# Weights of a mixture of experts: one load of 2 MiB per chunk in place of two of 1 MiB

## The chip, the cores and the metric

The kernel runs on one core of a Trainium2 chip. The metric is the device time of one execution in microseconds, as a median of several runs. One further execution was profiled; its rows are what is read here.

## The reference

Two transformer-like blocks run one after the other on 256 tokens of width 1024, in float32. The change touches one layer of the first block, a mixture of 8 experts with the two best taken per token:

```python
def moe_swiglu(u, w_router, wg, wu, wd):
    xf = u.reshape(bsz * seq, d)                      # 256 x 1024
    logits = (xf @ w_router).astype(F32)
    vals, idx = lax.top_k(logits, TOP_K_EXPERTS)      # 2 of 8
    w = jax.nn.softmax(vals, axis=-1)
    gate = jnp.sum(jax.nn.one_hot(idx, N_EXPERTS) * w[..., None], axis=1)
    for e in range(N_EXPERTS):
        y = y + gate[:, e:e + 1] * ((silu(xf @ wg[e]) * (xf @ wu[e])) @ wd[e])   # 1024 -> 3584 -> 1024
```

The rest (attention with selected keys, a dense feed-forward layer, an mLSTM mixer with a Fourier branch, a second mixture of 16 smaller experts) is not changed.

## The kernel before

All weights stream through a ring in SBUF of six slots with 16 KB per partition each (`ring`, `NSLOT`, `SLOT` = 4096 floats). A slot takes 2 MiB. SyncE (the `sync` block, queue SPq) issues nearly all loads in one fixed order; ahead of each it waits until TensorE has done with the slot's last content.

The first mixture (`first_mixture`, `mix[0]`, tag `m1`) works on a list of tiles. A tile is one expert with up to 96 of the tokens that chose it; the expert's number is read from a table made on the chip. Tiles with more than 80 tokens come first and use 96 columns (`wide`), the others 80 (`M.few`). Each tile runs over 7 chunks of 512 hidden columns (`CH`), and a chunk has three weights of 2 MiB: gate, up and down, each with a slot of its own (`M.slots`). Per chunk TensorE does

- gate: 8 row blocks `k`, each times the tile's inputs `M.xg`, into bank 0; then ScalarE takes silu of it
- up: the first three of four column groups for all `k`, then, after a wait for silu, the fourth for all `k`; VectorE multiplies with silu into `M.hidden`
- down: four groups `f` of hidden rows, added into banks 2 and 3 over all chunks

All these products are recorded at L754. Each float32 product gives two records of TensorE, so a chunk has 384 of them and a tile 2688. Between two tiles TensorE gathers the next tile's inputs (L740), turns the sums (L807) and scatters them to tokens (L813).

There is one set of weights in SBUF: the gate of chunk c + 1 goes into the slot that chunk c has used, while TensorE works on up and down of chunk c. The load is cut in two halves of 1 MiB with 8 KB per partition: for gate and up the halves are `k` 0 to 3 and 4 to 7, for down `f` 0, 1 and 2, 3. Each half has its own landing semaphore (`M.land[0..5]`), is waited for just before its first product, and is loaded again when its last product is done (`granule`, `granule_used`; the counts `M.g`, `M.u`, `M.dn` rise by two per chunk). As the fourth column group of up comes last, `M.u` rises for both halves near the end of up. SyncE goes through the six halves in order. The first chunk of the first tile is loaded ahead of the mixture.

Weights outside this mixture are loaded in whole slots, 16 KB per partition.

Of the kernel before, what the change touches and what calls it, by code (L numbers as in the profile page):

```python
# [26 lines left out]
E1 = 8  # L27
F1 = 3584
E2 = 16
F2 = 512  # L30
# [9 lines left out]
SLOT = 4096  # L40
# [40 lines left out]
def program(nc, A, out):  # L81
    with ExitStack() as ctx:
# [9 lines left out]
        ring = sb("ring", [P, NSLOT, SLOT])  # L92
        pack = sb("pack", [P, NPACK])
        posi = sb("posi", [P, T], I32)
# [132 lines left out]
                self.clA, self.clV = sem(f"{tag}_cleared_low"), sem(f"{tag}_cleared_high")  # L227
                self.ytA, self.ytV, self.tr = sem(f"{tag}_sums_low"), sem(f"{tag}_sums_high"), sem(f"{tag}_transposed")

        mix = [Mix("m1", E1, F1, 96, 6, posi[:, 0:64], 80), Mix("m2", E2, F2, 64, 6, posi[:, 64:192], 0)]  # L230
        by_token = sq.rearrange("p a n -> p (a n)").rearrange("p (t n) -> p t n", t=NT)
        res = sem("results")
        act_took = sem("act_took"); dve_took = sem("dve_took")
# [37 lines left out]
        place, freed = {}, {}  # L271
# [208 lines left out]
        def _(pe):  # L480
# [264 lines left out]
            def first_mixture():  # L745
                M = mix[0]
                N, CH = M.N, M.CH
                wg, wu = (slot_view(M.slots[r], KT, 512) for r in range(2))
                wd = slot_view(M.slots[2], 4, D)

                def block(out, w, x, c0, **kw):

                    for hc in range(2):
                        mm = pe.matmul(out(HD * hc), w[:, c0 + HD * hc:c0 + HD * hc + HD], x, skip_group_check=True, **kw)  # L754
                    return mm

                pe.wait_ge(M.sel, 1)
                pe.wait_ge(*mark["byt"][-1])
                gather(M)
                pe.wait_ge(s_zero, 1)  # L760
                pe.wait_ge(s_grt, 2)
                pe.wait_ge(s_tab, 1)
                def tile(q, W):
                    pe.wait_ge(M.xgA, q + 1)
                    pe.wait_ge(M.xgV, q + 1)
                    pe.wait_ge(M.clA, q + 1)
                    pe.wait_ge(M.clV, q + 1)
                    pe.matmul(psum[:, 1, 511:512], zeros[:], zeros[:, 0:1], start=True, stop=True, skip_group_check=True)
                    with pe.Fori(0, CH) as c:
                        n = q * CH + c  # L770
                        for k in range(KT):
                            if k % 4 == 0:
                                pe.wait_ge(M.land[k // 4], n * 16 + 16)
                            for f in range(4):
                                mm = block(lambda r: psum[r:r + HD, 0, N * f:N * f + W], wg[:, k, :], M.xg[:, k, 0:W], P * f,
                                           start=(k == 0 and f == 0), stop=(k == KT - 1))
                            if k % 4 == 3:
                                mm.then_inc(M.g, 1)
                        for k in range(KT):
                            if k % 4 == 0:  # L780
                                pe.wait_ge(M.land[2 + k // 4], n * 16 + 16)
                            for f in range(3):
                                mm = block(lambda r: psum[r:r + HD, 1, N * f:N * f + W], wu[:, k, :], M.xg[:, k, 0:W], P * f,
                                           start=(k == 0 and f == 0), stop=(k == KT - 1))
                        mm.then_inc(M.ua, 1)
                        pe.wait_ge(M.sg, n + 1)
                        for k in range(KT):
                            mm = block(lambda r: psum[r:r + HD, 0, 4 * N:4 * N + W], wu[:, k, :], M.xg[:, k, 0:W], P * 3,
                                       start=(k == 0), stop=(k == KT - 1))
                            if k % 4 == 3:  # L790
                                mm.then_inc(M.u, 1)
                        for f in range(4):
                            if f in (0, 3):
                                pe.wait_ge(M.hid, n * 2 + (1 if f == 0 else 2))
                            if f % 2 == 0:
                                pe.wait_ge(M.land[4 + f // 2], n * 16 + 16)
                            for k in range(KT):
                                mm = block(lambda r: psum[r:r + HD, 2 + k // 4, N * (k % 4):N * (k % 4) + W], wd[:, f, :],
                                           M.hidden[:, 0, N * f:N * f + W], P * k, start=False, stop=False)
                            if f % 2:  # L800
                                mm.then_inc(M.dn, 1)
                    pe.wait_ge(M.sel, q + 2)
                    gather(M)
                    pe.wait_ge(M.ytA, q + 1)
                    pe.wait_ge(M.ytV, q + 1)
                    for k in range(KT):
                        mm = pe.transpose(psum[0:N, 2 + k // 4, P * (k % 4):P * (k % 4) + P], M.sums[:, k, :], ident)  # L807
                    mm.then_inc(M.tr, 1)
                    pe.wait_ge(M.yA, q + 1)
                    pe.wait_ge(M.yV, q + 1)  # L810
                    pe.wait_ge(M.selg, q + 1)
                    for k in range(KT):
                        mm = pe.matmul(psum[:, 4 + k // 2, T * (k % 2):T * (k % 2) + T], rows_by_slot[0:N, P * k:P * k + P],  # L813
                                       M.selG[0:N, :], start=False, stop=False, skip_group_check=True)
                        if k in (1, 3, 5):
                            mm.then_inc(s_sumb, 1)
                    mm.then_inc(M.s, 1)

                last = pe.value_load(M.tab[0:1, TABLE:TABLE + 1], min_val=0, max_val=TABLE - 2)
                wide = pe.value_load(M.tab[0:1, TABLE + 1:TABLE + 2], min_val=1, max_val=TABLE - 2)  # L820
                with pe.Fori(0, wide) as q:
                    tile(q, N)
                with pe.Fori(wide, last + 1) as q:
                    tile(q, M.few)
# [77 lines left out]
            for p in range(FIRST // 2):  # L902
                keep_busy(3 - 2 * p)
                w = [chunk(f"ada0.{2 * p + i}") for i in range(2)]
                b, copied = open_job(pe, "mrow", "A")
                for k in range(KT // 2):
                    for i in range(2):
                        for half in range(2):
                            r, kk = 64 * i + 32 * half, k + KT // 2 * half
# [23 lines left out]
            w = chunk("win.3")  # L933
# [3 lines left out]
            w = chunk("win.4")  # L937
# [3 lines left out]
            w = chunk("win.0")  # L941
# [5 lines left out]
            w = chunk("win.1")  # L947
# [5 lines left out]
            w = chunk("win.2")  # L953
# [16 lines left out]
            for n in range(2):  # L970
                w = chunk(f"wout.{n}")
                for i in range(2):
# [3 lines left out]
                    if 2 * n + i:  # L976
                        c = 6 + 2 * n + i
# [41 lines left out]
            w = chunk("wkv.0")  # L1019
# [3 lines left out]
            w = chunk("wkv.1")  # L1023
# [3 lines left out]
            w = chunk("wkv.2")  # L1027
# [4 lines left out]
            for n, nm in enumerate(("w1k", "w1v")):  # L1032
                w = chunk(nm)
# [1353 lines left out]
        def _(sp):  # L2387
# [15 lines left out]
                load(n)  # L2403
            WEIGHTS = ("moe_w_gate", "moe_w_up", "moe_w_down")

            def granule(e, c, i):

                M = mix[0]
                r, j = i // 2, i % 2
                w = A[WEIGHTS[r]][bass.ds(e, 1)][:, c, :, SLOT // 2 * j:SLOT // 2 * j + SLOT // 2]  # L2410
                dst = ring[:, M.slots[r], SLOT // 2 * j:SLOT // 2 * j + SLOT // 2]
                sp.dma_start(dst, w.rearrange("e p n -> p (e n)")).then_inc(M.land[i], 16)

            def granule_used(q, c, i):

                M = mix[0]
                return (M.g, M.u, M.dn)[i // 2], q * (2 * M.CH) + (2 * c + i % 2 + 1)

            M = mix[0]
            CH = M.CH  # L2420
            for i in range(6):
                if i % 2 == 0:
                    sp.wait_ge(*freed[occupant[M.slots[i // 2]]])
                granule(0, 0, i)
            for n in names[BEFORE_MOE1:AFTER_MOE1]:
                load(n)
            sp.wait_ge(s_tab, 1)
# [1 line left out]
            with sp.Fori(0, last) as q:  # L2429
                e = sp.value_load(M.tab[0:1, bass.ds(q, 1)], min_val=0, max_val=E1 - 1)  # L2430
                for c in range(CH - 1):
                    for i in range(6):
                        sp.wait_ge(*granule_used(q, c, i))
                        granule(e, c + 1, i)
                e = sp.value_load(M.tab[0:1, bass.ds(q + 1, 1)], min_val=0, max_val=E1 - 1)
                for i in range(6):
                    sp.wait_ge(*granule_used(q, CH - 1, i))
                    granule(e, 0, i)
            e = sp.value_load(M.tab[0:1, bass.ds(last, 1)], min_val=0, max_val=E1 - 1)
            for c in range(CH - 1):  # L2440
                for i in range(6):
                    sp.wait_ge(*granule_used(last, c, i))
                    granule(e, c + 1, i)
            for r in range(3):
                occupant[M.slots[r]] = f"first{r}"
                freed[f"first{r}"] = granule_used(last, CH - 1, 2 * r + 1)
            for n in names[AFTER_MOE1:]:
                load(n)

# [150 lines left out]
```

## Time and profile before

| | |
|---|---|
| median of 3 runs | 2075.75 us (2075.08 to 2092.02) |
| profiled execution | 2082.44 us, span 2080.4 us |
| TensorE busy | 1938.5 us (93%) |
| VectorE, ScalarE busy | 572.8 us, 445.3 us |
| mean granted TensorE clock | 0.968 of full speed |
| HBM read | 619.47 MB |

The span is the time from the first to the last instruction of the profiled execution. An engine's busy time counts instructions of its own, not issues of transfers. The share of time in which the 16 DMA engines are busy is shown beside it, and a view by windows tells both for a stretch of the span.

### The profile page before, as it was taken

Reading aid. Unit: us, or ns where it says so; the run is one execution under the profiler, and the core shown is the slowest. Engines: PE = TensorE matmul, PEld = TensorE weight load, DVE = VectorE, ACT = ScalarE, POOL = GpSimd, SP = SyncE. Lnnn points to the kernel's source line nnn. Section 1 sums busy time; section 2 is a strip of 40 time slices with the busy share of each in tenths; the row PEclk is TensorE's granted clock in tenths of the full one; section 3 lists DMA queues with packets and bytes.
Section 4 is the critical chain, followed back from the end, with each engine's and each line's share of the span. In section 5 each row is a group of like instructions: output and inputs, shape, how many; then the busy total and the mean of one; then the engine's idle time right before and its main releaser. Section 6 shows DMA issues by size and latency. Waiting matters only on the chain.

```text
span 2080.4 us, 70905 instructions
## 1 busy us (share of the span) xinstructions
PE 1938.5 (93%) x32806; PEld 1704.7 (82%) x32807; DVE 572.8 (28%) x1309; ACT 445.3 (21%) x886; POOL 24.7 (1%) x44
## 2 busy tenths in 40 slices
PE   7879999999999999999999999999999999778988
PEld 4668888888557899999999999999998787656666
DVE  2687733341452401000010101010104253411222
ACT  3351000042653211111111111111113422311112
POOL 0000000000010000000000000000000000000000
PEclk9999999999899899999999999999999989899999
DMA  9617878734464598998999999999995213385895
GB/s 399 234 64 283 348 312 330 287 121 162 192 247 190 204 384 346 390 391 354 423 398 422 403 422 400 422 399 423 404 423 214 81 42 121 131 354 242 339 411 238
DMA packets 68328, 621.58 MB, mean 299 GB/s; under 512 B 7584, under 2 KB 7840, under 8 KB 8480
## 3 DMA queue, kind: packets, MB, share of 16 engines
q1 hardware_dynamic: 64224, 566.80, 67.2%
q0 software_dynamic: 3456, 50.33, 5.9%
q10 hardware_dynamic: 576, 3.42, 0.4%
q8 instruction: 53, 0.87, 0.2%
q14 instruction: 19, 0.16, 0.0%
HBM read 619.47 MB, written 1.05 MB: 298 GB/s over the span
## 4 chain that ended last, share of the span: by engine, by line
PE 74%; DMA 17%; DVE 4%; ACT 3%; issue 1%; SPq 0%; DVEq 0%; POOL 0%; ACTq 0%; POOLq 0%
PE psum L754 28%; DMA ring<-in_moe_w_up 11%; PE psum L552 9%; DMA ring<-in_w_up 4%; PE psum L836 4%; PE psum L651 4%; PE psum L668 4%; PE psum L677 4%; PE psum L740 2%; PE psum L886 2%; PE psum L507 1%; PE psum L531 1%; PE psum L1272 1%; DMA ring<-in_w_ada.0 1%; PE psum L813 1%
## 5 line engine op out<-in xcount | busy, mean ns | idle before, releaser
L754 PE MATMUL psum<-uT,ring 128*64 128x80 f32 (+1 forms) x14336 | 545.6, 237 | 14.2 <-DMA ring<-in_moe_w_up 11.5
L754 PEld LDWEIGHTS psum<-uT,ring 128*64 128x64 f32 x14336 | 528.6, 137 | 26.9 <-DMA ring<-in_moe_w_up 18.3
L754 PE MATMUL psum<-arena,ring 128*64 128x80 f32 (+1 forms) x7168 | 270.5, 236 | 2.4 <-issue 1.9
L754 PEld LDWEIGHTS psum<-arena,ring 128*64 128x64 f32 x7168 | 264.8, 137 | 2.7 <-issue 2.1
L1859 DVE TENSOR_TENSOR arena<-arena,psum 128x288 f32<-128x288 f32 x56 | 25.4, 454 | 691.0 <-PE psum L754 691.0
L1459 ACT ACTIVATE arena<-psum 128x384 f32<-128x384 f32 x56 | 27.5, 490 | 662.5 <-PE psum L754 662.5
L836 PE MATMUL psum<-ring,uT 128*32 128x128 f32 x3584 | 110.7, 286 | 34.1 <-DMA ring<-in_w_up 19.0
L836 PEld LDWEIGHTS psum<-ring,uT 128*32 128x32 f32 x3584 | 104.8, 115 | 45.9 <-DMA ring<-in_w_up 20.5
L1690 DVE SCALAR_TENSOR_TENSOR arena<-ring,cact,arena 128x512 f32<-128x512 f32 x168 | 126.3, 752 | 5.7
L552 PE MATMUL psum<-uT,ring 128*128 128x256 f32 (+1 forms) x496 | 112.5, 388 | 11.2 <-ACT arena L1355 9.3
L552 PEld LDWEIGHTS psum<-uT,ring 128*128 128x128 f32 (+1 forms) x496 | 94.8, 193 | 27.6 <-issue 8.4
L552 PE MATMUL psum<-arena,ring 128*128 128x256 f32 x384 | 86.0, 386 | 3.3 <-ACT arena L1342 1.9
L552 PEld LDWEIGHTS psum<-arena,ring 128*128 128x128 f32 x384 | 73.7, 193 | 14.0 <-issue 2.0
L668 PE MATMUL psum<-uT,ring 128*128 128x256 f32 x352 | 77.8, 379 | 1.0 <-ACT uT L1342 1.0
L651 PE MATMUL psum<-arena,ring 128*128 128x256 f32 x352 | 78.1, 380 | 0.0
L677 PE MATMUL psum<-uT,ring 128*128 128x256 f32 x352 | 77.8, 379 | 0.0
L668 PEld LDWEIGHTS psum<-uT,ring 128*128 128x128 f32 x352 | 66.8, 190 | 10.8 <-issue 1.8
L651 PEld LDWEIGHTS psum<-arena,ring 128*128 128x128 f32 x352 | 66.7, 190 | 9.8 <-issue 0.8
L677 PEld LDWEIGHTS psum<-uT,ring 128*128 128x128 f32 x352 | 66.9, 190 | 9.1
L1459 ACT ACT_TABLE_LOAD x56 | 71.8, 1283 | 2.0 <-issue 0.4
L886 PE MATMUL psum<-ring,arena 128*32 128x512 f32 x448 | 53.1, 612 | 6.3 <-DMA ring<-in_w_down 6.3
L740 PE MATMUL psum<-score,sq 128*64 128x64 f32 (+1 forms) x1536 | 56.6, 232 | 0.0
(432 smaller groups left out, 1817.1 us busy)
## 6 DMA issues: line engine op xcount, KB each, us to landing
ring<-in_moe_w_gate SPq DMA_DIRECT2D x112, 1024.0 KB, 9.4
ring<-in_moe_w_up SPq DMA_DIRECT2D x112, 1024.0 KB, 9.4
ring<-in_moe_w_down SPq DMA_DIRECT2D x112, 1024.0 KB, 10.6
ring<-in_w_ada.0 SPq DMA_DIRECT2D x12, 2048.0 KB, 17.3
ring<-in_w_ada.1 SPq DMA_DIRECT2D x12, 2048.0 KB, 14.0
ring<-in_w_ada SPq DMA_DIRECT2D x12, 2048.0 KB, 9.2
ring<-in_w_up SPq DMA_DIRECT2D x8, 2048.0 KB, 14.1
ring<-in_w_down SPq DMA_DIRECT2D x8, 2048.0 KB, 11.4
```

What stands on the lines that cost most here:

```text
L507: mm = pe.matmul(psum[32 * x:32 * x + 2, 0, :], c2[:, k, :], ada2_step.w[x][:, k, :], start=(k == 0), stop=(k == KT - 1), skip_group_check ...
L552: mm = pe.matmul(b[0:rows, T * j:T * j + T], wt[:, k, c0 + P * j:c0 + P * j + rows], X[:, k, :], start=(k == 0), stop=(k == kt - 1))
L651: mm = pe.matmul(psum[:, 4 + j // 2, T * (j % 2):T * (j % 2) + T], down.w[:, 2 * (h % 2) + f, P * j:P * j + P], hid[:, h % 2, f, :], start ...
L668: mm = pe.matmul(psum[:, h % 2, T * f:T * f + T], ffn.g[:, k, 256 * (h % 2) + P * f:256 * (h % 2) + P * f + P], X[:, k, :], start=(k == 0) ...
L677: mm = pe.matmul(psum[:, 2 + h % 2, T * f:T * f + T], ffn.u[:, k, 256 * (h % 2) + P * f:256 * (h % 2) + P * f + P], X[:, k, :], start=(k = ...
L740: mm = pe.matmul(psum[HD * hc:HD * hc + HD, M.gbank[k // 4], o:o + N], by_token[:, t, P * k + HD * hc:P * k + HD * hc + HD], M.pick[:, t, ...
L754: mm = pe.matmul(out(HD * hc), w[:, c0 + HD * hc:c0 + HD * hc + HD], x, skip_group_check=True, **kw)
L836: mm = pe.matmul(psum[SUB * f:SUB * f + SUB, r, P * s:P * s + P], M.xg[:, k, SUB * s:SUB * s + SUB], w[3 * s + r][:, k, P * f:P * f + P], ...
L886: mm = pe.matmul(psum[r:r + SUB, 2 + half, :], M.hidden[:, 1, P * s + SUB * f:P * s + SUB * f + SUB], w[3 * s + 2][:, f, 512 * half:512 * ...
L1459: act.activation(M.silu[:, 0, :], psum[:, 0, 0:4 * N], ACT.Silu).then_inc(M.sg, 1)
L1690: V(stt(acc, w[:, k, :], cact[:, k:k + 1], acc, ALU.mult, ALU.add), s_acc if k == KT - 1 else None)
L1859: tt(M.hidden[:, 0, 0:3 * N], M.silu[:, 0, 0:3 * N], psum[:, 1, 0:3 * N], ALU.mult).then_inc(M.hid, 1)
```

## The change

Each of gate, up and down is loaded as one piece of 2 MiB, with 16 KB per partition. There are three landing semaphores in place of six. TensorE waits once per weight, ahead of its first product, and SyncE waits until the whole weight has been used (the second count of the chunk) before it loads the next into the slot. The bytes, the products, their order and the slots are the same. The mixture issues 168 loads in place of 336.

```diff
-        mix = [Mix("m1", E1, F1, 96, 6, posi[:, 0:64], 80), Mix("m2", E2, F2, 64, 6, posi[:, 64:192], 0)]
+        mix = [Mix("m1", E1, F1, 96, 3, posi[:, 0:64], 80), Mix("m2", E2, F2, 64, 6, posi[:, 64:192], 0)]
...
-                            if k % 4 == 0:
-                                pe.wait_ge(M.land[k // 4], n * 16 + 16)
+                            if k == 0:
+                                pe.wait_ge(M.land[0], n * 16 + 16)
...
-                            if k % 4 == 0:
-                                pe.wait_ge(M.land[2 + k // 4], n * 16 + 16)
+                            if k == 0:
+                                pe.wait_ge(M.land[1], n * 16 + 16)
...
-                            if f % 2 == 0:
-                                pe.wait_ge(M.land[4 + f // 2], n * 16 + 16)
+                            if f == 0:
+                                pe.wait_ge(M.land[2], n * 16 + 16)
...
-            def granule(e, c, i):
+            def granule(e, c, r):
 
                 M = mix[0]
-                r, j = i // 2, i % 2
-                w = A[WEIGHTS[r]][bass.ds(e, 1)][:, c, :, SLOT // 2 * j:SLOT // 2 * j + SLOT // 2]
-                dst = ring[:, M.slots[r], SLOT // 2 * j:SLOT // 2 * j + SLOT // 2]
-                sp.dma_start(dst, w.rearrange("e p n -> p (e n)")).then_inc(M.land[i], 16)
+                w = A[WEIGHTS[r]][bass.ds(e, 1)][:, c, :, :]
+                sp.dma_start(ring[:, M.slots[r], :], w.rearrange("e p n -> p (e n)")).then_inc(M.land[r], 16)
 
-            def granule_used(q, c, i):
+            def granule_used(q, c, r):
 
                 M = mix[0]
-                return (M.g, M.u, M.dn)[i // 2], q * (2 * M.CH) + (2 * c + i % 2 + 1)
+                return (M.g, M.u, M.dn)[r], q * (2 * M.CH) + (2 * c + 2)
...
-                    for i in range(6):
-                        sp.wait_ge(*granule_used(q, c, i))
-                        granule(e, c + 1, i)
+                    for r in range(3):
+                        sp.wait_ge(*granule_used(q, c, r))
+                        granule(e, c + 1, r)
```

The loops of the last chunk of a tile and of the last tile are changed in the same way.

## Rows read from the trace of the kernel before

**Rows 1.** The page: busy tenths of TensorE and of the DMA engines in 40 slices
```profile
PE   7879999999999999999999999999999999778988
...
DMA  9617878734464598998999999999995213385895
```

**Rows 2.** Windows, L754 alone, eight tiles: stretch, length, busy us (records), clock, DMA share, GB/s
```profile
701.45:812.51 111.06, 111.06 (x2688) 110.88 (x2688) 1.00 0.93 373
820.80:931.83 111.03, 111.03 (x2688) 110.84 (x2688) 1.00 0.93 369
940.11:1041.15 101.04, 96.29 (x2688) 94.03 (x2688) 1.00 0.97 392
1049.60:1147.80 98.20, 95.94 (x2688) 93.86 (x2688) 1.00 0.99 409
1156.22:1254.93 98.71, 96.16 (x2688) 93.96 (x2688) 1.00 1.00 412
1263.31:1362.07 98.76, 96.16 (x2688) 93.96 (x2688) 1.00 1.00 410
1370.46:1468.59 98.13, 95.94 (x2688) 93.90 (x2688) 1.00 1.00 410
1476.98:1575.31 98.33, 96.10 (x2688) 94.00 (x2688) 1.00 1.00 413
```

**Rows 3.** Timeline of TensorE, start of a narrow tile: start us, length us, engine, line, what
```profile
1263.31 9.07 PE L754 MATMUL psum<-uT,ring 128*64 128x80 f32 x256
1272.22 4.60 PE L754 MATMUL psum<-arena,ring 128*64 128x80 f32 x128
1276.64 9.08 PE L754 MATMUL psum<-uT,ring 128*64 128x80 f32 x256
```

**Rows 4.** The chain that ended last, late chunks of a narrow tile: start us, length us, what
```profile
1205.97 11.85 DMA ring<-in_moe_w_up
...
1217.86 3.01 PE psum L754 x80
...
1232.78 3.01 PE psum L754 x80
```

**Rows 5.** Windows, all engines: length, PE, PEld, DVE, ACT, POOL busy, clock, DMA share, GB/s
```profile
24.00:30.00 6.00, 4.46 (x34) 2.43 (x30) 0.17 (x1) 0.60 (x1) 0.00 (x0) 1.00 1.01 431
...
1225.00:1240.00 15.00, 14.25 (x392) 13.60 (x388) 0.71 (x2) 1.77 (x2) 0.00 (x0) 1.00 1.01 421
...
1970.00:1985.00 15.00, 10.78 (x224) 6.86 (x224) 1.77 (x6) 2.26 (x3) 1.05 (x2) 0.89 1.01 433
...
2030.00:2045.00 15.00, 15.00 (x378) 11.64 (x374) 3.87 (x12) 3.03 (x5) 0.00 (x0) 1.00 1.00 425
```

**Rows 6.** Timeline of SyncE's queue: pairs of issues, from the first's start to the second's end
```profile
823.79 2.94 SPq L2412 DMA_DIRECT2D ring<-in_moe_w_gate  x2
830.89 0.99 SPq L2412 DMA_DIRECT2D ring<-in_moe_w_up  x2
834.19 2.97 SPq L2412 DMA_DIRECT2D ring<-in_moe_w_down  x2
...
952.06 4.69 SPq L2412 DMA_DIRECT2D ring<-in_moe_w_down  x2
...
1265.94 2.53 SPq L2412 DMA_DIRECT2D ring<-in_moe_w_gate  x2
1271.87 0.89 SPq L2412 DMA_DIRECT2D ring<-in_moe_w_up  x2
1274.64 2.54 SPq L2412 DMA_DIRECT2D ring<-in_moe_w_down  x2
```

**Rows 7.** The page: loads by tensor, number, KB each, median us from issue to landing
```profile
ring<-in_moe_w_up SPq DMA_DIRECT2D x112, 1024.0 KB, 9.4
...
ring<-in_w_in SPq DMA_DIRECT2D x3, 2048.0 KB, 7.6
...
ring<-in_ffn_w_gate SPq DMA_DIRECT2D x1, 1024.0 KB, 4.7
```

More of the change, by code:

```diff
@@ L2404, in _ @@
             WEIGHTS = ("moe_w_gate", "moe_w_up", "moe_w_down")
-            def granule(e, c, i):
+            def granule(e, c, r):
                 M = mix[0]
-                r, j = i // 2, i % 2
-                w = A[WEIGHTS[r]][bass.ds(e, 1)][:, c, :, SLOT // 2 * j:SLOT // 2 * j + SLOT // 2]
-                dst = ring[:, M.slots[r], SLOT // 2 * j:SLOT // 2 * j + SLOT // 2]
-                sp.dma_start(dst, w.rearrange("e p n -> p (e n)")).then_inc(M.land[i], 16)
-            def granule_used(q, c, i):
+                w = A[WEIGHTS[r]][bass.ds(e, 1)][:, c, :, :]
+                sp.dma_start(ring[:, M.slots[r], :], w.rearrange("e p n -> p (e n)")).then_inc(M.land[r], 16)
+            def granule_used(q, c, r):
                 M = mix[0]
-                return (M.g, M.u, M.dn)[i // 2], q * (2 * M.CH) + (2 * c + i % 2 + 1)
+                return (M.g, M.u, M.dn)[r], q * (2 * M.CH) + (2 * c + 2)
             M = mix[0]
             CH = M.CH
-            for i in range(6):
-                if i % 2 == 0:
-                    sp.wait_ge(*freed[occupant[M.slots[i // 2]]])
-                granule(0, 0, i)
+            for r in range(3):
+                sp.wait_ge(*freed[occupant[M.slots[r]]])
+                granule(0, 0, r)
             for n in names[BEFORE_MOE1:AFTER_MOE1]:
@@ L2431, in _ @@
                 for c in range(CH - 1):
-                    for i in range(6):
-                        sp.wait_ge(*granule_used(q, c, i))
-                        granule(e, c + 1, i)
+                    for r in range(3):
+                        sp.wait_ge(*granule_used(q, c, r))
+                        granule(e, c + 1, r)
                 e = sp.value_load(M.tab[0:1, bass.ds(q + 1, 1)], min_val=0, max_val=E1 - 1)
-                for i in range(6):
-                    sp.wait_ge(*granule_used(q, CH - 1, i))
-                    granule(e, 0, i)
+                for r in range(3):
+                    sp.wait_ge(*granule_used(q, CH - 1, r))
+                    granule(e, 0, r)
             e = sp.value_load(M.tab[0:1, bass.ds(last, 1)], min_val=0, max_val=E1 - 1)
             for c in range(CH - 1):
-                for i in range(6):
-                    sp.wait_ge(*granule_used(last, c, i))
-                    granule(e, c + 1, i)
+                for r in range(3):
+                    sp.wait_ge(*granule_used(last, c, r))
+                    granule(e, c + 1, r)
             for r in range(3):
                 occupant[M.slots[r]] = f"first{r}"
-                freed[f"first{r}"] = granule_used(last, CH - 1, 2 * r + 1)
+                freed[f"first{r}"] = granule_used(last, CH - 1, r)
             for n in names[AFTER_MOE1:]:
```

## The prediction

> **What bounds the kernel now.** Start with the page's busy digits in slices [rows 1]. From about 700 to 1575 us, the stage of the first mixture, TensorE and the DMA engines both stand at 9 tenths, so either could set the pace. The windows by tile of the work list separate them [rows 2]. Eight tiles of seven chunks run there. Two wide tiles (96 columns) take 111.06 and 111.03 us with TensorE busy all of it and the DMA engines at 0.93: they are bound by TensorE, 15.87 us a chunk. Six narrow tiles (80 columns) have the DMA engines at 0.97 to 1.00, and TensorE is idle for 2 to 3 us in each (4.75 in the first). The timeline of TensorE [rows 3] gives the narrow chunk without a wait: the first of a tile runs from 1263.31 to 1276.64, 13.33 us: 8.91 for gate and up, of which gate is about 4.43, and 4.42 for down. The chain of waits [rows 4] shows the later ones: the landing of the second half of up comes round every 14.92 us (1217.86 to 1232.78). Six pieces of 1 MiB in 14.92 us are 6.29 MB, or 421.7 GB/s, the 421 of the window in that stretch [rows 5]. So a narrow tile begins with full buffers at TensorE's pace, falls back to the transfer's pace after three or four chunks, and ends there. What the change is worth is therefore decided in the six narrow tiles, by when each transfer starts, how fast it runs, and how much work is left when the last one lands.
>
> **The wide tiles: nothing.** With whole pieces the next gate is issued when now the second half of gate is, the start of the second of the two issues: 823.79 + 2.94 - 0.33 = 826.40, which is 5.60 us into the tile [rows 6] (0.33 us is one issue, half of what the pairs of up show beyond their gap). A piece of 2 MiB that finds the queue empty lands 7.6 us after its issue [rows 7]: at 13.2, and it is wanted at 15.87. Up is issued at 831.55, 10.75 in, lands at 18.4, wanted at 21.2; down at 836.83, 16.03 in, lands at 23.6, wanted at 26.5. Each has some 2.7 us to spare, and the three take less of the DMA engines than the chunk lasts. Cost: nothing, up to the point at which a piece takes over 10.2 us.
>
> **The narrow tiles: the first load.** By the same reading of rows 6, with the tile's start at 1263.31, gate's second issue starts at 1268.14 (4.83 us in), up's at 1272.43 (9.12), down's at 1276.85 (13.54). The first halves, which now go out at 2.63, 8.56 and 11.33, no longer go early. Gate is the one that matters, as up's halves are both freed in the last quarter of up, half a microsecond apart. Gate of chunk 1 then lands at 4.83 + 7.6 = 12.43, before TensorE wants it at 13.3. Up would land alone at 16.7, but stands behind gate in the queue.
>
> **The rate.** I write S for the time of a 2 MiB piece in a busy queue. No row shows a mixture weight in rows of 16 KB. The nearest are the other loads, all of that form [rows 5]: 431 GB/s in 24 to 30 us, 433 in the second mixture, 425 in another stretch of it, against 421 for the present 8 KB rows. I take 430, S = 4.88 us (2.097 MB / 430); the ends are 4.84 (433) and 4.97 (421.7, no gain). Three pieces are 14.64 us a chunk in place of 14.92, still over TensorE's 13.3, so the pace stays the transfer's. The queue must never run dry for that. A gate that lands is multiplied in 4.43 us, its successor is issued 0.40 us later (4.83 less 4.43), and 7.6 us later it could land: 12.43 us, under 14.64, so 2.2 us of slack, and up and down, issued 0.2 us after their work, have a little more.
>
> **The sum of a narrow tile.** From gate of chunk 1 on, every piece lands S after the one before it. Down of chunk 6, 17 pieces later, lands at 12.43 + 17 x 4.88 = 95.39 us. After that its whole product is still to be done, 4.42 us, and about 0.04 for the wait: 99.85 us. Now the five later narrow tiles take 98.20, 98.71, 98.76, 98.13 and 98.33 us, together 492.1 [rows 2]; five times 99.85 is 499.3, so 7.2 us more. The first narrow tile (101.04 us) has a stop ahead of the end of its chunk 0, by which the second half of down is issued at 952.06 + 4.69 - 0.33 = 956.42, 16.31 in [rows 6]; it lands at 23.9 rather than 22.2, and the tile becomes 99.85 + 1.7 = 101.6, 0.5 more. Where it comes from: before, the last chunk had most of its work done when the last half landed; now 4.42 us of down stand behind the last landing, and the first gate leaves 2.2 us later. The higher rate gives back 17 x 0.09 = 1.5 us a tile. The ends of S move a narrow tile by -0.7 and +1.5 us, all six by -4 and +9.
>
> **Around the tiles: nothing.** Between two tiles TensorE does 8.4 us of gather, turn and scatter. The last down is freed at the end of the tile and has till 8.9 us into the next one and more, so all three slots are full in time; the queue is now just empty there for some 5 us, which the sum has in its 12.43. Waits for silu and the hidden rows stand behind the same products as now. SyncE makes 168 loads in place of 336, in the same order of release (gate, up, down), and nothing else is queued there till the loads after the mixture, which wait for the last gate as now and are wanted over 20 us later. The first three loads come long before the mixture.
>
> **Sum.** 7.2 + 0.5 = 7.7 us on the profiled span of 2080.4, so 2088; this execution took 2082.44 in all and lies 6.7 above the median of the runs shown, 2075.75. On the median: **2084 us** (+0.4%). A measurement of this kernel tells apart about 1%, 21 us.
>
> One ceiling stands beside it: the rates in the rows lie between 421 and 433 GB/s. The Trainium skill, page DMA: Bandwidth & Descriptors, section Specifications, puts the fabric's ceiling at 435 GB/s; by it a piece could not take less than 4.82 us and a narrow tile not less than 98.8, so larger rows could not turn the sign. The trace agrees so far as the highest window shown is 433.
>
> **Rivals.** *Latency takes over (slower).* The slack of 2.2 us is gone if a whole piece that queues behind nothing needs over 9.8 us, for example as its slowest DMA engine decides when 16 KB rows lie next to others. From that point every further microsecond comes in each of six chunks of six tiles, 36 us: with 1 us over, 2075.8 + 8 + 36 = 2120. Against it: the 2 MiB loads that met an empty queue took 7.6, and a loop with two pieces queued at a time is no thinner than that of the loads in 24 to 30 us. For it: no row shows this loop. With 0.4 us over it already passes 1%. *The transfer gains much (faster).* If something were paid anew with each DMA, half as many would save it, up to the bound that TensorE sets: 7 x 13.3 = 93.1 us a narrow tile, some 5.3 below now, 32 in all: 2044. Against it: the DMA engines read 1.01 in the bound stretch [rows 5], so no time between pieces is left to save. The Trainium skill has the rule behind this rival: on the same page, section Anatomy of one DMA, a DMA is fitted as 2.0 us plus its bytes at 436 GB/s, and its rules for kernel authors advise to coalesce small transfers. Paid one after another, that would be 26.4 us a chunk now and 20.4 after; the trace has 14.92, so the fixed part is covered by the pieces in flight. *No gain in rate*, the queue at 421.7 as now: 7.7 + 9 = 17 us more, 2093. *The halves never mattered*: if TensorE caught up within a wait that is there anyway, the time stays at 2076; that needs S of 4.80, 437 GB/s.
>
> **How the numbers follow.** The forecast with S from 4.84 to 4.93: 0.68 (2079 to 2089 and the scatter of a median of few runs); no gain in rate: 0.10; no difference at all: 0.07; latency: 0.12; large gain: 0.03. The first three lie within 1%. Range: 2075 to 2098; the top takes in the case of no gain in rate and the beginning of the latency case. Faster by over 1% 0.03, within 1% 0.85, slower by over 1% 0.12.
>
> **What the profile after would show.** Wide tiles of 111.0 us still, with TensorE busy throughout. Narrow ones of about 99.9 us, in which from chunk 2 on TensorE waits before gate, up and down alike, some 0.45 us each, in a round of 14.6 us; first gate load of a tile 4.8 us after its start; DMA windows of about 430 GB/s. It would be wrong if the round were longer than 14.97 with the DMA share under 1 (latency), or if wide tiles had waits for a DMA. What I can't exclude: the granted clock fell to 0.89 in the window of the second mixture where TensorE was busy 72% of the time [rows 5]; here it stays busy over 90% and I count no fall.

## The result, and the profile after

| | before | after |
|---|---|---|
| median of 17 runs | 2079.96 us | 2096.55 us |
| lowest, highest | 2075.08, 2092.02 us | 2092.83, 2109.14 us |
| profiled execution: time, span | 2082.44, 2080.4 us | 2094.45, 2092.4 us |
| ratio after / before | | 1.0082, 95% interval 1.0067 to 1.0096 |

The changed kernel is 17 us slower, 14 to 20 by the interval. The forecast was slower by 8 us, at 2084, with a range to 2098. Of the absolute miss of 12.6 us, 4.2 come from the median of before, which stood at 2075.75 in the first three runs. The cost of the change itself was forecast at half its size.

The windows by tile, L754 alone, to be set against [rows 2]: stretch, length, busy us of TensorE and of its weight loads (records), clock, DMA share, GB/s.

```profile
699.65:811.30 111.65, 111.53 (x2688) 111.11 (x2688) 1.00 0.93 366
819.58:930.61 111.03, 111.03 (x2688) 110.84 (x2688) 1.00 0.93 370
938.90:1040.73 101.83, 97.37 (x2688) 94.39 (x2688) 1.00 0.95 399
1049.02:1150.73 101.71, 96.94 (x2688) 94.20 (x2688) 1.00 0.95 399
1159.02:1259.99 100.97, 96.93 (x2688) 94.25 (x2688) 1.00 0.95 400
1268.27:1369.76 101.49, 96.88 (x2688) 94.12 (x2688) 1.00 0.95 400
1378.04:1479.59 101.55, 96.90 (x2688) 94.15 (x2688) 1.00 0.95 399
1487.88:1589.76 101.88, 96.88 (x2688) 94.13 (x2688) 1.00 0.95 398
```

Read lengths and DMA share together. The wide tiles are as before to 0.6 us (the first) and 0.0 (the second). The narrow ones are some 3 us longer, and the DMA engines are busy for 0.95 of them instead of 1.00: transfers have become a smaller share of a tile that they still set the pace of. From here on a tile is measured from its first product to the start of the next gather; by that measure, the same for all kernels, the last five narrow tiles averaged 98.62 us before and 101.59 after, and all six together took 594.4 and 609.9 us. In the first narrow tile TensorE also stands still for 0.2 to 2.2 us at a time without a wait that the profile shows, and the tile scatters by several us between kernels (101.3 to 105.7), so averages are of the last five.

The timeline of TensorE in the narrow tile that starts at 1159 (start us, length us; in brackets idle time ahead and its releaser), against [rows 3, 4]:

```profile
1158.95 9.07 PE L754 MATMUL psum<-uT,ring 128*64 128x80 f32 x256
1167.85 4.60 PE L754 MATMUL psum<-arena,ring 128*64 128x80 f32 x128
1172.28 9.30 PE L754 MATMUL psum<-uT,ring 128*64 128x80 f32 x256
1181.92 4.65 PE L754 MATMUL psum<-arena,ring 128*64 128x80 f32 x128 [0.34 <-DVE arena L1861]
1186.72 4.65 PE L754 MATMUL psum<-uT,ring 128*64 128x80 f32 x128 [0.15 <-DMA ring<-in_moe_w_gate]
1191.62 4.65 PE L754 MATMUL psum<-uT,ring 128*64 128x80 f32 x128 [0.26 <-DMA ring<-in_moe_w_up]
1196.61 4.65 PE L754 MATMUL psum<-arena,ring 128*64 128x80 f32 x128 [0.34 <-DVE arena L1861]
...
1250.36 4.65 PE L754 MATMUL psum<-uT,ring 128*64 128x80 f32 x128 [0.25 <-DMA ring<-in_moe_w_up]
1255.34 4.65 PE L754 MATMUL psum<-arena,ring 128*64 128x80 f32 x128 [0.34 <-DVE arena L1861]
1259.79 2.43 PE L740 MATMUL psum<-score,sq 128*64 128x96 f32 x54
```

After one chunk at TensorE's pace each product starts when its weight has landed: up comes round from 1191.62 to 1250.36 in four rounds, 14.69 us each, where it was 14.92 [rows 4]. The wait ahead of down is put down to VectorE's L1861, but down waits for two things, one after the other, VectorE's result and its weight. The landing records have each down landing 4.89 us after its up (1191.58 and 1196.47 here). In the last five narrow tiles all 30 such products start 0.135 to 0.136 us after that landing, while VectorE ends 0.03 to 0.05 us ahead of the start; in e5 below it ends up to 0.68 us ahead and the start still follows the landing by 0.135. So the transfer sets the pace in this row too.

SyncE's queue, against [rows 6], one issue a weight now: first the wide tile, then the narrow one.

```profile
825.21 0.34 SPq L2410 DMA_DIRECT2D ring<-in_moe_w_gate  x1
830.34 0.33 SPq L2410 DMA_DIRECT2D ring<-in_moe_w_up  x1
835.61 0.33 SPq L2410 DMA_DIRECT2D ring<-in_moe_w_down  x1
...
1163.79 0.34 SPq L2410 DMA_DIRECT2D ring<-in_moe_w_gate  x1
1168.06 0.33 SPq L2410 DMA_DIRECT2D ring<-in_moe_w_up  x1
1172.49 0.33 SPq L2410 DMA_DIRECT2D ring<-in_moe_w_down  x1
```

The first load of the narrow tile leaves 1163.79 - 1158.95 = 4.84 us in. Ahead of it the queue stands empty, as these windows show (all engines, then clock, DMA share, GB/s); the last is the bound stretch, and behind it stands the same window of the kernel before:

```profile
1159.50:1164.00 4.50, 4.50 (x138) 4.50 (x134) 0.67 (x3) 0.36 (x1) 0.00 (x0) 1.00 0.02 7
1166.00:1168.00 2.00, 2.00 (x66) 2.00 (x62) 0.45 (x1) 0.00 (x0) 0.00 (x0) 1.00 0.79 319
1210.00:1250.00 40.00, 38.03 (x1052) 36.77 (x1048) 2.09 (x6) 3.55 (x4) 0.00 (x0) 1.00 1.01 429
```

```profile
1210.00:1250.00 40.00, 37.75 (x1022) 35.81 (x1018) 1.73 (x5) 4.04 (x5) 0.00 (x0) 1.00 1.01 422
```

When the mixture ends the changed kernel is 14.3 us behind (1589.76 against 1575.47), though it had started it 1.8 us earlier; the spans differ by only 12.0. The stages outside are the same code, and the start of the mixture alone came between 698.1 and 708.1 us in the profiles of this study. So the experiments are compared by their tiles.

### The profile page after: what moved, and what is told of

Read it like the earlier page. It is cut to its first block, busy times and chain, and to the rows that moved or that the text cites. A ratio compares the mean times of both kernels' runs of the same rounds, so it can differ in the third digit from the quotient of the medians.

```text
span 2092.4 us, 70462 instructions
## 1 busy us (share of the span) xinstructions
PE 1940.2 (93%) x32806; PEld 1705.6 (82%) x32807; DVE 572.5 (27%) x1309; ACT 445.4 (21%) x886; POOL 24.7 (1%) x44
## 4 chain that ended last, share of the span: by engine, by line
PE 69%; DMA 22%; DVE 4%; ACT 3%; issue 1%; DVEq 0%; SPq 0%; POOL 0%; ACTq 0%; POOLq 0%
PE psum L754 23%; DMA ring<-in_moe_w_up 16%; PE psum L552 9%; DMA ring<-in_w_up 4%; PE psum L836 4%; PE psum L651 4%; PE psum L668 4%; PE psum L677 4%; PE psum L740 2%; PE psum L886 2%; PE psum L531 1%; PE psum L507 1%; PE psum L1272 1%; DMA ring<-in_w_ada.0 1%; PE psum L813 1%
## 5 line engine op out<-in xcount | busy, mean ns | idle before, releaser
L754 PE MATMUL psum<-uT,ring 128*64 128x80 f32 (+1 forms) x14336 | 540.2, 237 | 15.5 <-DMA ring<-in_moe_w_up 10.3
L754 PEld LDWEIGHTS psum<-uT,ring 128*64 128x64 f32 x14336 | 526.3, 137 | 26.4 <-DMA ring<-in_moe_w_up 16.0
L754 PE MATMUL psum<-arena,ring 128*64 128x80 f32 (+1 forms) x7168 | 272.5, 236 | 12.2 <-DVE arena L1861 11.9
L754 PEld LDWEIGHTS psum<-arena,ring 128*64 128x64 f32 x7168 | 265.3, 137 | 17.3 <-DVE arena L1861 16.5
L552 PEld LDWEIGHTS psum<-arena,ring 128*128 128x128 f32 x384 | 74.9, 196 | 14.3 <-issue 2.0
```

Of the source, the lines that this page charges most:

```text
L552: mm = pe.matmul(b[0:rows, T * j:T * j + T], wt[:, k, c0 + P * j:c0 + P * j + rows], X[:, k, :], start=(k == 0), stop=(k == kt - 1))
```

## The experiments

Of the change, e1 undoes the size of the loads alone; e2 keeps nothing but the whole waits, e3 nothing but the whole frees. `M.land` has six semaphores again in all of them, and the code is that of before but for what is shown.

**e1, two loads for each whole weight.**

```diff
-                return (M.g, M.u, M.dn)[i // 2], q * (2 * M.CH) + (2 * c + i % 2 + 1)
+                return (M.g, M.u, M.dn)[i // 2], q * (2 * M.CH) + (2 * c + 2)
...
-                            if k % 4 == 0:
-                                pe.wait_ge(M.land[k // 4], n * 16 + 16)
+                            if k == 0:
+                                pe.wait_ge(M.land[0], n * 16 + 16)
+                                pe.wait_ge(M.land[1], n * 16 + 16)
```

(up and down alike)

> Waits and frees as in the changed kernel (whole weights), but each weight still comes as two loads of 1 MiB with 8 KB rows: the row size alone is undone. Narrow tiles took 594.4 us together before (first product to first gather) and 609.9 after the change. Theory (two ends of a tile cost, larger rows give some back): a pair takes 4.97 us in the busy queue instead of the 4.89 of a whole piece, 17 of them make 1.4 us a tile, narrow tiles 618 us together, the run 25 us over before. Rival (the rate comes from how many loads are queued, not from the row size, or the halved number of loads is what costs): 610 us, or back towards 594.

Measured: 2103.58 us, ratio to before 1.012 (1.0078 to 1.0163), 25 us over; narrow tiles 614.9 us together, 102.29 on average. So whole waits and frees cost 3.67 us a tile, and the larger loads give back 0.70 of it. The rate came as expected: a pair every 4.97 us against 4.89, 1.2 us over 16 pieces. The other 0.5 is lost again at the start of the tile: by the landing records gate of the second chunk was in after 12.25 us as a pair and after 12.76 us as a whole piece, on average. A whole piece differs from a pair in two things, the row and the number of loads. The packets tell them apart: in the bound stretch of one tile (35 to 80 us in) a packet of 8 KB takes 0.314 us on average, in e1 as before, and one of 16 KB 0.614 us, 2.1% less per byte. So the gain in rate comes from the rows. Windows of one narrow tile, all engines:

```profile
1160.95:1263.50 102.55, 97.08 (x2695) 94.78 (x2695) 6.19 (x17) 11.13 (x13) 0.00 (x0) 1.00 0.96 396
```

**e2, only TensorE's waits whole** (the second part of the diff of e1).

> Loads and frees by half as before; only TensorE waits for both halves ahead of a weight's first product. Theory: the landings stay where they were, but behind the last one of a tile stands the whole down product, 4.65 us in place of 2.3: a narrow tile of 100.9 us, the six 608 us together, 14 us over before. Rival (the loss is at the start of the tile, by the later first load): 594, as before.

Measured: 2094.53 us, ratio 1.0088 (1.0061 to 1.0114); narrow tiles 607.6, on average 100.83, 2.21 over before.

**e3, only the frees whole** (the first part of that diff).

> Loads and waits by half as before; SyncE alone waits for the whole weight to be used before it issues both halves. Theory: the first gate load leaves 4.8 us into the tile in place of 2.6 and every landing after it is about 2.1 us late: a narrow tile of 100.6 us, the six 607 us together. Rival (the queue is behind anyway, so a later first load is absorbed; all of the loss is at the end of the tile): 594, as before.

Measured: 2093.15 us, ratio 1.0066 (1.0041 to 1.0091); narrow tiles 604.6, on average 100.61, 1.99 over before. One tile of e2, then the same of e3:

```profile
1163.92:1264.92 101.00, 96.62 (x2694) 94.60 (x2695) 6.18 (x17) 11.13 (x13) 0.00 (x0) 1.00 0.98 403
```

```profile
1155.23:1255.80 100.57, 97.22 (x2694) 94.37 (x2695) 6.19 (x17) 11.13 (x13) 0.00 (x0) 1.00 0.98 405
```

Both rivals that put all of the loss in one place fall. The late free and the late wait cost some 2 us a tile each, 4.2 in sum; together in e1 they cost 3.7. Both results are as expected.

**e4, halves at both ends of a tile.** TensorE keeps its half waits. SyncE chooses per chunk; a whole piece raises the second semaphore of its pair at once, the first when it lands.

```diff
+            def halved(c, r):
+                return c == CH - 1 or (c, r) == (1, 0)
...
+                    if whole:
+                        if j == 0:
+                            sp.dma_start(ring[:, M.slots[r], :], w.rearrange("e p n -> p (e n)")).then_inc(M.land[2 * r], 16)
+                        else:
+                            sp.sem_inc(M.land[2 * r + 1], 16)
```

> TensorE waits by half as before. SyncE loads whole pieces of 2 MiB, except the gate of a tile's second chunk and all of its last chunk, which go in halves. Theory: first load as early as before, last product as short as before, and 13 of 18 pieces at 4.89 in place of 4.97 us: a narrow tile of about 97.7 us against 98.6, the six 588 to 590 us together, 5 us under before and 20 under the changed kernel. Rival (whole pieces cost something in the middle of a tile, by a wait ahead of each product): between 594 and 610.

Measured: 2091.6 us, ratio 1.0051 (1.0029 to 1.0073); narrow tiles 602.6 us together, 99.91 on average. A miss: 1.3 us a tile slower than before where 0.9 faster was expected. The landing records show where. In the tile that starts at 1156.33:

```
landed at              gap to the one ahead (us)
gate, second half  1167.10   3.23
up, whole          1173.14   6.03
down, whole        1179.70   6.57
gate, whole        1184.60   4.89
```

Up is issued 9.1 us into the tile whatever gate did, here 1.7 us before gate's second half lands, and the piece behind it is slow as well. A second part is TensorE's: down of the sixth chunk, whole, kept it till 1243.00, 2.1 us after the first half of the last gate had landed (1240.90), and a full 13.6 us of products followed. On average a tile ran on for 3.3 us behind its last landing, where it was 2.5 before.

**e5, only gate of the second chunk in halves** (`(c, r) == (1, 0)`).

> Only gate of a tile's second chunk is loaded in halves. As the prediction had it, with the first load leaving 2.2 us earlier, all landings would come about 1.5 us earlier: 600 us for the narrow tiles. As the restart is seen now (up leaves 9.1 us into the tile whatever gate did, finds the queue empty, and down is slow behind it), nothing is gained: 609 to 611 us, as with all whole.

Measured: 2093.12 us in its one run; narrow tiles 612.8 us with a first one of 105.7, and 101.42 on average against 101.59 all whole. The earlier first load gains 0.2 us, as the second reading had it. Up does land 1.5 us earlier than with all whole (16.98 us into the tile against 18.50), but down follows it after 6.25 us, not 4.89, and comes only 0.15 earlier (23.24 against 23.39). The prediction's picture, in which an earlier first load shifts every landing, does not hold for gate alone.

**e6, halves for the last chunk and the down ahead of it** (`c == CH - 1 or (c, r) == (CH - 2, 2)`), and **e9, halves for the second chunk only** (`c == 1`).

> Only down of the sixth and all of the last chunk of each tile are loaded in halves. Theory: the start as with all whole (down of the second chunk lands at 23.3), the last half lands at 97.0 and 2.35 us of product are left: narrow tiles of 99.4 us, 596 to 597 us together. Rival (only the start costs): 610.

> Only the second chunk of each tile is loaded in halves, all else whole. Theory: down of that chunk lands at 21.8 us as before instead of 23.3, 15 whole pieces follow, and whole products stand behind the last landing, 4.8 us: narrow tiles of 100.0 us, 600 us together (609.9 with all whole). Rival (only the end of a tile costs): 610.

Measured: e6 2093.5 us in its one run, narrow tiles 598.7 us together, 99.73 on average: 1.9 us a tile come back at the end. e9 2093.48 us in its one run, 608.7 together (its first narrow tile had 104.7), 100.80 on average: 0.8 come back at the start, of the 1.6 expected. One tile of e6, one of e9:

```profile
1163.45:1263.04 99.59, 96.15 (x2695) 94.17 (x2695) 6.18 (x17) 11.14 (x13) 0.00 (x0) 1.00 0.97 406
```

```profile
1165.74:1266.32 100.58, 96.49 (x2694) 94.34 (x2695) 6.18 (x17) 11.14 (x13) 0.00 (x0) 1.00 0.97 404
```

**e8, halves in the second and last chunk and in the down between**, whole pieces elsewhere (`c in (1, CH - 1) or (c, r) == (CH - 2, 2)`).

> Whole pieces of 2 MiB only where the queue is long behind: halves for all of a tile's second and last chunk and for down of the sixth, whole pieces in between. The run with both ends halved but up and down of the second chunk whole gave 602.6 us for the six narrow tiles where 588 to 590 was expected; its queue had run empty before up and the two pieces after that landed 6.0 and 6.6 us apart in place of 4.89. Theory (a restart of the queue with whole pieces is what was missed, the middle of the tile gives 0.08 us a piece back): the second chunk lands as before, at 21.8 us for down, the last landing comes at 95.5 and the tile ends at 97.9 us: 587 to 591 us together, 4 us under before, about the smallest difference that shows. Rival (whole pieces cost something in the middle too): 597 or more.

Measured: 2082.95 us against 2081.59 of before beside it, ratio 1.001 (0.9992 to 1.0027); narrow tiles 596.4 us, 98.79 on average against 98.62 before. It takes back the loss and gains nothing, where 4 us under before had been expected. The timelines of SyncE and TensorE show the switch from halves to whole pieces:

```profile
1175.93 2.55 SPq L2425 DMA_DIRECT2D ring<-in_moe_w_down  x2
1182.75 0.33 SPq L2419 DMA_DIRECT2D ring<-in_moe_w_gate  x1
1187.04 0.33 SPq L2419 DMA_DIRECT2D ring<-in_moe_w_up  x1
```

```profile
1186.78 4.65 PE L754 MATMUL psum<-arena,ring 128*64 128x80 f32 x128
1191.49 4.65 PE L754 MATMUL psum<-uT,ring 128*64 128x80 f32 x128
1197.33 4.65 PE L754 MATMUL psum<-uT,ring 128*64 128x80 f32 x128 [1.20 <-DMA ring<-in_moe_w_up]
```

Down's second half landed at 1185.53, gate 5.92 us later, up another 5.84, where a busy queue lands one every 4.89. These two gaps cost 2.0 us, more than the 0.08 a piece that eleven whole pieces save.

Put together for all 535 whole pieces that the last five narrow tiles use, in the changed kernel, e4, e5, e6, e8 and e9: the lead, which is how long before the landing of the transfer ahead a piece had been issued, and the gap between the two landings.

```
lead          pieces   gap, median (range), us
none (empty)      10   7.6 to 8.2 from issue to landing
1.0 to 3.0 us     19   6.16 (4.99 to 6.80)
3.0 to 3.8 us     20   6.04 (5.32 to 6.57)
3.8 to 4.7 us     12   4.89 (4.86 to 5.84)
4.7 us and up    474   4.89 (4.78 to 5.15)
```

A piece issued 3.5 us ahead would, by the 7.6 us of an empty queue [rows 7], land 4.1 us after the other and so be held by the rate alone. It lands 6.0 after it.

The landing records also say where in a tile each kernel loses. Averages of the last five narrow tiles, us from the first product; gate, up and down are those of the second chunk, in full:

| kernel | gate | up | down | last landing | next gather |
|---|---|---|---|---|---|
| before | 11.05 | 16.48 | 21.46 | 96.13 | 98.62 |
| after | 12.76 | 18.50 | 23.39 | 96.81 | 101.59 |
| e1 | 12.25 | 17.94 | 22.93 | 97.50 | 102.29 |
| e2 | 10.54 | 16.07 | 21.05 | 96.04 | 100.83 |
| e3 | 12.39 | 18.34 | 23.58 | 98.12 | 100.61 |
| e5 | 10.72 | 16.98 | 23.24 | 96.64 | 101.42 |
| e9 | 10.92 | 16.03 | 21.13 | 96.01 | 100.80 |

After the change up lands 2.0 us later than before. The larger rows win back 1.3 us on the way, so the last landing is 0.7 late, and the tile runs on behind it for 4.8 us in place of 2.5: 3.0 in all.

**c1 and c2, all tiles wide.** TensorE uses 96 columns in every tile (`tile(q, M.few)` becomes `tile(q, N)`), c1 on the kernel before and c2 on the changed one.

> Control, with the loads of before: TensorE uses 96 columns in every tile, so that all eight tiles are bound by TensorE at 15.87 us a chunk. All theories: 111.1 us a tile, the six formerly narrow ones 666 to 669 us together, 72 us over before.

> The same control with the loads of the changed kernel. Theory (the change costs only where the transfer sets the pace, by landings that come later and work that is left behind the last one): nothing is left of it, 666 to 669 us as with halves, and the two times agree within 0.2%. Rival (whole pieces cost something by themselves, in waits ahead of each product or in a shorter lead of each load): over 2 us a tile more than with halves.

Measured: 2151.84 us (2146.49 to 2158.7) and 2150.3 us (2146.82 to 2158.1); the six tiles together 667.0 and 667.7 us. Where TensorE sets the pace the change costs 0.1 us a tile, and nothing that the times of the runs show. The same tile of c1, then of c2:

```profile
1178.77:1289.92 111.15, 111.15 (x2694) 111.15 (x2695) 6.18 (x17) 11.13 (x13) 0.00 (x0) 1.00 0.93 370
```

```profile
1177.06:1288.64 111.58, 111.58 (x2694) 111.27 (x2695) 6.17 (x17) 11.13 (x13) 0.00 (x0) 1.00 0.93 368
```

The 0.4 us in that tile of c2 is the largest of the six.

## Why the prediction was right or wrong

The sign, the place and the kinds of cost were right. The size was half of what was measured, in both the trace (1.42 us a tile forecast, 2.97 measured) and the runs (8 and 17 us). That 2096.55 us lies in the range is in part luck: it is 1.5 us under the top, which had been put there for two cases that did not come, no gain in rate and the beginning of latency.

- **What bounds.** Confirmed: wide tiles bound by TensorE as before, narrow ones bound by the transfer, a round of 14.69 us where 14.64 was forecast.
- **The rate.** S was taken as 4.88 from loads of other weights and is 4.89 (428 to 429 GB/s): 0.2 us a tile from that. The case of no gain in rate did not come. That the measured 17 us equals its price is chance, as the round shows.
- **The wide tiles: nothing.** Right as to the time: of the 0.6 us that the first wide tile grew by, 0.3 are in its first chunk, whose weights had long landed, and 0.2 in its last, where down began 0.14 us after its piece; c2 is 0.1 us a tile over c1. The margin was misjudged. Each piece was to land some 2.7 us before it is wanted; in the changed kernel the median from the second chunk on is 0.9 and the least 0.14, because pieces behind another one took up to 10.35 us from issue, not 7.6. In c2, 8 of 144 pieces took more than the 10.2 us named as the limit, and 5 products began 0.04 to 0.35 us late.
- **The narrow tiles: the first load.** This is the mis-sized term. The issue came at 4.84 us as read. The landing of gate was forecast at 12.43 and came at 12.53 to 13.06, 12.76 on average; up was to follow 4.88 later and came 5.74 later on average (four of five 5.80 to 6.17). That is 1.2 us of the 1.55 missing. The sum had "from gate of chunk 1 on, every piece lands S after the one before it"; after a restart the first gap is longer. The trace of before had it: the second half of its first gate load landed 3.5 to 4.0 us behind the first in four of the five tiles (2.5 in the last), where 2.49 is the busy gap. It went into the measured 98.6 of before but not into the modelled 99.85 of after.
- **The last product.** Forecast 4.42 and 0.04 behind the last landing; the rows have 4.79 (landing at 1255.20, next gather at 1259.99), as a product that starts after a wait takes 4.65 to the end of its last record and 0.14 to start. The windows of before ended 0.2 us ahead of the gather, which takes off part: 0.14 net.
- **The reason for the first-load term** was only half right. e3 shows the late frees cost 2.0 us a tile, as expected. But e5 shows that gate's earlier load alone returns 0.2 of it. In e9 the first halves of all three weights of the second chunk leave early, as before the change, and down lands 2.3 us earlier than with all whole (21.13 against 23.39); the return to whole pieces behind it costs 1.2 in one gap (6.1 us), so that 0.8 is left at the end. Halves that leave late, in e3, do not help (23.58). So it pays when halves of all three weights leave early, and not when gate's alone does. Whether up and down must be halves for it, or only early, was not tried apart.
- **Latency takes over** did not come in the round, where the DMA share is 1.01. A small form of it did, in the first one or two pieces of a tile. The 2.2 us of slack had been worked out from a latency of 7.6 us, and a piece with 3.0 to 3.8 us of lead took about 9.5. In the round up and down are issued with 5.0 to 5.2 us of lead, so the long gaps were some 1.2 us away, not 2.2. One ground given against this rival was also wrong: the loop was held to be no thinner than the queue of the loads in 24 to 30 us, and it is. By the landing records of before, three to five loads stand issued and not yet landed there from 24.67 us on (SyncE's rows below); in the round of the changed kernel it is two.

```profile
1.65 2.19 SPq L2396 DMA_DIRECT2D ring<-in_w_ada.0  x4
3.88 21.74 SPq L2396 DMA_DIRECT2D ring<-in_a_w_in  x3
25.66 8.05 SPq L2396 DMA_DIRECT2D ring<-in_w_ada.0  x2
```

- **Large gain.** The fit of 2.0 us plus bytes in the Trainium skill, page DMA: Bandwidth & Descriptors, section Anatomy of one DMA, is given there for transfers issued from GpSimd; these are SyncE's. The rival fell by the trace all the same, with 14.69 us for three pieces in the round.

## What to carry to other kernels

Where a stream is bound by its transfers, the time of a stretch is the first landing plus the pieces plus the work behind the last landing. Size the pieces by those two ends, not by the rate: here 1.6% of rate was worth 0.7 us a tile, and whole waits and frees cost 3.7. Where a term of the sum restarts from an empty queue, take the first two or three gaps from a restart in the trace, not the steady gap. And a latency read from a load that met an empty queue is too short for one that stands behind another.

## What the runs showed of the hardware

A load of 2 MiB in rows of 16 KB lands every 4.89 us in a busy queue (429 GB/s), two of 1 MiB in rows of 8 KB every 4.97 us (422 GB/s). A 2 MiB load that met an empty queue in a narrow tile landed 7.6 to 8.2 us after its issue. In the narrow tiles, a whole piece issued 3.0 to 3.8 us before the landing of the one ahead landed 5.3 to 6.6 us after it, one with 4.7 us of lead or more 4.8 to 5.2. Why a load whose start should be hidden behind the one in flight still loses a microsecond was not settled. In the changed kernel the packets at the head of a tile's first gate load take 0.9 to 2.5 us each, where 0.61 us is usual, and those at the head of up 1.1 to 2.3 us in the four tiles in which up came late; in the fifth, where up had 3.95 us of lead and came after 4.88, none of up's took over 0.72. Nothing tried here separates the cause of that.
